# Decoder step on one core: first weight tile in two halves, early table load, squares summed on VectorE, another pair of banks for the third query tile

## The diff under test

- The first weight tile is loaded in two transfers, slices 0 to 3 behind the first two x transfers, slices 4 to 7 behind the fourth. Its high part and its low part are made in the same halves, with semaphores of their own for the first half, and TensorE waits for the second only ahead of slice 4.
- ScalarE runs a copy of one column into `rs` before it waits for any load.
- VectorE adds the eight slices of squares into the first, and TensorE multiplies that one slice by the ones, behind the second query tile instead of the first. The squares come later in ScalarE's order, behind the high part of the second weight tile.
- The third query tile goes to `pair[3]` and doesn't wait for an eviction.

```diff
--- before.py
+++ after.py
@@ -363,6 +363,8 @@
         raw_in = [sem(f"raw_loaded{r}") for r in range(RING)]
         hi_made = sem("weights_hi_made")
         lo_made = sem("weights_lo_made")
+        first_in, first_hi, first_lo = sem("first_half_loaded"), sem("first_half_hi"), sem("first_half_lo")
+        mix_sums, mix_summed = sem("mix_squares_step"), sem("mix_squares_summed")
         lo2_made = sem("later_weights_lo_made")
         tile_done = sem("tile_done")
         out_used = sem("out_used")
@@ -452,9 +454,12 @@
                         sp.wait_ge(lo_made, i * RING + (r - RING + 1))
                         load_tile(i, r)
 
-            for k in range(KT // 2):
+            load_x(0)
+            load_x(1)
+            sp.dma_start(w_raw[0][:, 0:KT // 2, :], wtiles[0][:, 0:KT // 2, :]).then_inc(first_in, 16)
+            for k in range(2, KT // 2):
                 load_x(k)
-            load_tile(0, 0)
+            sp.dma_start(w_raw[0][:, KT // 2:KT, :], wtiles[0][:, KT // 2:KT, :]).then_inc(raw_in[0], 16)
             for k in range(KT // 2, KT):
                 load_x(k)
             for r in range(1, RING):
@@ -591,7 +596,14 @@
                 nc.gpsimd.tensor_tensor(w_lo[r % RING][:, :, :], w_raw[r % RING][:, :, :],
                                         w_hi[r % RING][:, :, :].bitcast(F32), ALU.subtract).then_inc(lo_made, 1)
 
-            with pool.Fori(0, T_GB // RING) as i:
+            for half, made, done in ((0, first_hi, first_lo), (1, hi_made, lo_made)):
+                ks = slice(half * KT // 2, (half + 1) * KT // 2)
+                pool.wait_ge(made, 1)
+                nc.gpsimd.tensor_tensor(w_lo[0][:, ks, :], w_raw[0][:, ks, :], w_hi[0][:, ks, :].bitcast(F32),
+                                        ALU.subtract).then_inc(done, 1)
+            for r in range(1, RING):
+                low_part(0, r)
+            with pool.Fori(1, T_GB // RING) as i:
                 for r in range(RING):
                     low_part(i, r)
             for r in range(AHEAD):
@@ -669,9 +681,17 @@
             def project(i, t, hi, lo, before=None, after=None):
 
                 r, out = t % RING, pair[t % 2]
-                pe.wait_ge(lo_made, i * RING + (t + 1))
-                pe.wait_ge(out_used, i * RING + (t + 1))
+                if isinstance(i, int) and i == 0 and t == T_Q:
+                    pe.wait_ge(first_lo, 1)
+                else:
+                    pe.wait_ge(lo_made, i * RING + (t + 1))
+                if isinstance(i, int) and i == 0 and t == T_Q + 2:
+                    out = pair[3]
+                else:
+                    pe.wait_ge(out_used, i * RING + (t + 1))
                 for k in range(KT):
+                    if isinstance(i, int) and i == 0 and t == T_Q and k == KT // 2:
+                        pe.wait_ge(lo_made, 1)
                     if before is not None:
                         before(k)
                     for w, xs in ((w_hi, (hi, lo)), (w_lo, (hi,))):
@@ -704,8 +724,12 @@
 
             project(0, T_Q, XG_hi, XG_lo, before=lambda k: pe.wait_ge(xl_made, k + 1))
             pe.wait_ge(masks_made, 2)
-            sum_squares(0, pair[2], lambda k: sq_mix[:, k, :, :])
-            for t in range(T_Q + 1, T_Q + KT):
+            project(0, T_Q + 1, XG_hi, XG_lo)
+            pe.wait_ge(mix_summed, 1)
+            for a in range(2):
+                mm = nc.tensor.matmul(pair[2][:, 512 * a:512 * a + HALF], ones[:, :], sq_mix[:, 0, a, :], start=True, stop=True)
+            mm.then_inc(sq_used, KT)
+            for t in range(T_Q + 2, T_Q + KT):
                 project(0, t, XG_hi, XG_lo)
             pe.wait_ge(wg_lo_made, 1)
             for k in range(KT):
@@ -1085,17 +1109,23 @@
                                              tokens[:, ND:ND + NX].unsqueeze(1).broadcast_to([P, FOLD, NX]), ACT.Copy)
                     nc.scalar.activation(H_hi[:, k, :, :], ht[k % 2][:, :, :], ACT.Copy).then_inc(hh_made, 1)
 
+            act.wait_ge(masks_step, 9)
+            nc.scalar.activation(rs[:, 0, 0:1], eps_col[:, 0:1], ACT.Copy)
             act.wait_ge(vec_in, 16)
             for k in range(KT):
                 act.wait_ge(x_in[k], 16)
                 nc.scalar.activation(XG_hi[:, k, :, :], X[:, k, :, :], ACT.Copy,
                                      scale=vec[:, G_MIX, k:k + 1]).then_inc(xh_made, 1)
-                if k == KT // 2:
-                    weights_hi(0, 0)
+                if k == 1:
+                    act.wait_ge(first_in, 16)
+                    nc.scalar.activation(w_hi[0][:, 0:KT // 2, :], w_raw[0][:, 0:KT // 2, :], ACT.Copy).then_inc(first_hi, 1)
+                if k == KT // 2 - 1:
+                    act.wait_ge(raw_in[0], 16)
+                    nc.scalar.activation(w_hi[0][:, KT // 2:KT, :], w_raw[0][:, KT // 2:KT, :], ACT.Copy).then_inc(hi_made, 1)
+            weights_hi(0, 1)
             squares(X, range(KT // 2), lambda k: (x_in[k], 16), sq_mix)
-            weights_hi(0, 1)
+            weights_hi(0, 2)
             squares(X, range(KT // 2, KT), lambda k: (x_in[k], 16), sq_mix)
-            weights_hi(0, 2)
             std(0, 2)
             for t in range(T_Q, T_K):
                 weights_hi(0, t + AHEAD)
@@ -1414,10 +1444,17 @@
                 nc.vector.scalar_tensor_tensor(out=XG_lo[:, k, :, :], in0=X[:, k, :, :], scalar=vec[:, G_MIX, k:k + 1],
                                                in1=XG_hi[:, k, :, :].bitcast(F32), op0=ALU.mult,
                                                op1=ALU.subtract).then_inc(xl_made, 1)
+            for k in range(1, KT):
+                dve.wait_ge(sq_made, k + 1)
+                if k > 1:
+                    dve.wait_ge(mix_sums, k - 1)
+                nc.vector.tensor_tensor(sq_mix[:, 0, :, :], sq_mix[:, 0, :, :], sq_mix[:, k, :, :],
+                                        ALU.add).then_inc(mix_sums if k < KT - 1 else mix_summed, 1)
             inverse(0)
             for t in range(T_Q, T_K):
                 dve.wait_ge(tile_done, t + 1)
-                nc.vector.tensor_tensor(Q[:, t, :, :], pv[t % 2], rs[:, :, :], ALU.mult).then_inc(out_used, 1)
+                nc.vector.tensor_tensor(Q[:, t, :, :], pv[3 if t == T_Q + 2 else t % 2], rs[:, :, :],
+                                        ALU.mult).then_inc(out_used, 1)
                 for k in range(3 * (t - 1), min(KT, 3 * t)) if t else ():
                     split(X, G_MIX, 0, k)
                 if t == 4:
```

## The program it belongs to

```python
def rmsnorm(x, g):
    y = x32 * lax.rsqrt(jnp.mean(x32 * x32, axis=-1, keepdims=True) + EPS)
    return (y * g.astype(jnp.float32)).astype(x.dtype)

# layer:
#   h = rmsnorm(x, norm_mix)
#   q, k, v, o, gates, conv inputs, merge gates = split(h @ w_in)      # D_MODEL = 1024
#   mLSTM branch and short convolution, merged, projected and added to x
#   x += PEER(rmsnorm(x))      # product-key retrieval of 16384 experts
# final rmsnorm
```

## Baseline

| | |
|---|---|
| time, 3 runs | 2067.82 us median (2066.64 to 2074.22) |
| the profiled execution | 2073.28 us, span 2071.6 us |
| TensorE busy | 2020.1 us (98% of the span) |
| VectorE, ScalarE, GpSimd busy | 1429.7, 864.7, 924.8 us |
| mean granted TensorE clock | 0.993 of full |
| chain that ended last | PE 65%, DVE 19%, DMA 11%, POOL 2%, issue 1% |

### Its profile

One profiled execution on the slowest core, in us unless ns is written; L12 is line 12 of the kernel. 1 busy time (PEld: TensorE's weight loads), 2 busy tenths in 40 slices (PEclk: granted clock), 3 DMA queues, 4 the chain that ended last, 5 costly groups with the idle time before them and its releaser, 6 DMA issues.

```text
span 2071.6 us, 33162 instructions
## 1 busy us (share of the span) xinstructions
PE 2020.1 (98%) x12589; PEld 1882.1 (91%) x12589; DVE 1429.7 (69%) x2384; ACT 864.7 (42%) x1409; POOL 924.8 (45%) x541
## 2 busy tenths in 40 slices
PE   7999999999999999999999999999999999999998
PEld 7998799999999999999999999999988888888886
DVE  4403844343313369999997888876788888888886
ACT  4322421222233344455556766765333333333333
POOL 4432422343434333377775654654534444444440
PEclk9999999999999999999999999999999999999999
DMA  4220045422223322366779999999999999999994
GB/s 158 92 82 31 21 143 204 170 95 86 87 82 135 112 72 72 97 213 220 233 251 359 339 349 356 353 326 379 401 368 372 376 381 395 378 378 378 380 378 164
DMA packets 168126, 490.09 MB, mean 237 GB/s; under 512 B 17656, under 2 KB 58872, under 8 KB 166200
## 3 DMA queue, kind: packets, MB, share of 16 engines
q1 hardware_dynamic: 101176, 269.10, 36.3%
q0 software_dynamic: 46080, 167.79, 22.1%
q10 hardware_dynamic: 20736, 51.39, 6.3%
HBM read 426.11 MB, written 62.11 MB: 236 GB/s over the span
## 4 chain that ended last, share of the span: by engine, by line
PE 65%; DVE 19%; DMA 11%; POOL 2%; issue 1%; ACT 0%; DVEq 0%; ACTq 0%; POOLq 0%
PE pair L680 32%; PE pair L1004 26%; DMA erow<-in_urows,row_idx 8%; DVE erow L1856 4%; DMA erow<-in_urows,x_idx 3%; DVE o2a L1869 3%; DVE w_lo L1862 2%; DVE eq L1812 2%; POOL erow L651 2%; PE pair L854 1%; DVE eq L1810 1%; DVE pos L1783 1%; PE pair L897 1%; PE pair L788 1%; PE pair L760 1%
## 5 line engine op out<-in xcount | busy, mean ns | idle before, releaser
L591 POOL TENSOR_TENSOR w_lo<-w_raw,w_hi 128x1024 fp32r<-128x1024 f32 x160 | 404.3, 2534 | 528.5 <-ACT w_hi L1054 528.3
L968 PE MATMUL pair<-h_hi,w_hi 128*128 128x384 f32 x1024 | 357.8, 349 | 6.5 <-DVE w_lo L1862 4.2
L968 PE MATMUL pair<-h_lo,w_hi 128*128 128x384 f32 x1024 | 347.9, 340 | 0.0
L968 PE MATMUL pair<-h_hi,w_lo 128*128 128x384 f32 x1024 | 347.5, 339 | 0.0
L1054 ACT ACTIVATE w_hi<-w_raw 128x1024 fp32r<-128x1024 f32 x243 | 256.2, 1055 | 192.1 <-PE pair L680 118.7
L1004 PE MATMUL pair<-w_hi,p_hi 128*128 128x512 f32 x768 | 303.3, 395 | 2.5 <-DVE p_lo L1912 2.5
L1862 DVE TENSOR_TENSOR w_lo<-w_raw,w_hi 128x1024 fp32r<-128x1024 f32 x208 | 254.5, 1224 | 70.5 <-ACT w_hi L1362 64.4
L1004 PE MATMUL pair<-w_hi,p_lo 128*128 128x512 f32 x768 | 303.0, 395 | 0.0
L1004 PE MATMUL pair<-w_lo,p_hi 128*128 128x512 f32 x768 | 303.0, 395 | 0.0
L651 POOL DMA_INDIRECT erow<-in_urows,row_idx x128 | 220.7, 1724 | 180.2 <-DVE row_act L1856 160.7
L651 POOL DMA_INDIRECT erow<-in_vrows,row_idx x128 | 180.2, 1407 | 245.2 <-DVE y_tok L1899 229.2
(11 more groups left out here) (352 smaller groups left out, 3541.4 us busy)
## 6 DMA issues: line engine op xcount, KB each, us to landing
w_raw<-in_wtiles SPq DMA_DIRECT2D x368, 512.0 KB, 5.6
a_scratch<-a_ring ACTq DMA_DIRECT2D x128, 192.0 KB, 5.2
g_scratch<-g_st ACTq DMA_DIRECT2D x12, 2048.0 KB, 13.4
pg<-g_scratch SPq DMA_DIRECT2D x64, 384.0 KB, 9.3
pa<-a_scratch SPq DMA_DIRECT2D x64, 384.0 KB, 5.6
c_ring<-in_c0T SPq DMA_DIRECT2D x32, 256.0 KB, 2.8
o_cs<-cn_ring SPq DMA_DIRECT2D x32, 256.0 KB, 2.0
x_in<-in_x SPq DMA_DIRECT2D x8, 272.0 KB, 5.3
```

Source lines behind the costliest of these rows:

```text
L591: nc.gpsimd.tensor_tensor(w_lo[r % RING][:, :, :], w_raw[r % RING][:, :, :], w_hi[r % RING][:, :, :].bitcast(F32), ALU.subtract).then_inc( ...
L968: mm = nc.tensor.matmul(out[:, 0:ND], w[r][:, k, :], flat(x_part)[:, k, 0:ND], start=(k == 0 and w is w_hi and x_part is H_hi), stop=(k == ...
```

## On the chip

Run time went down by 0.51%.

The kernel takes 2059.07 us (median of 5 runs, 2056.58 to 2060.99), beside 2068.72 us for the kernel before (median of 5, 2066.64 to 2074.22). The ratio is 0.9949, with a 95% interval of 0.9932 to 0.9966: about 10.5 us less, between 7 and 14 us.

The account below looks back on a forecast made before the run. TensorE was taken to bound the first 40 us: a 5.8 us earlier start, less 1 us given back, plus 6.4 us of squares saved, about 11 us, gives 2067.8 - 11 = 2057 us, 2051 to 2063 in 8 of 10 cases.

Parts of the forecast that it names:

- TensorE bounds the stretch, so what starts it earlier or takes work from it moves everything: First 40 us: TensorE is the chain without a gap from its first product; starting earlier or doing less moves everything behind.
- The start, forecast at 7.8 us: TensorE's first matmul: claimed at about 7.8 us instead of 13.62, some 5.8 us earlier.
- The half tile was taken to land at about 6 us: Ahead of TensorE's start: half the first weight tile lands at about 6 us, high part 0.55, low part 1.2.
- The early table load, put as a link of the chain: Ahead of TensorE's start: a table load of 1.28 us in the releasing chain; loaded early, x0 and x1 cast by 5.8.
- One us given back ahead of the second tile: Second query tile: its weights are no longer hidden, it starts at about 17.4 us, giving back one of 5.8 us.
- The squares, 7.33 us to 0.92, 6.4 us less: Products of squares on TensorE: 32 matmuls taking 7.33 us become 4 taking 0.92, 6.4 us less.
- The sums done at 22.3 and costing nothing: VectorE's seven sums end at about 22.3 us, before the second query tile does at 23.4, and cost nothing.
- The fourth tile just finds its banks free: Fourth query tile, behind the third's end at 30.4 us: first query tiles leave their banks at about 29 and 30.
- The third tile's own banks: Third query tile: with banks of its own it starts at about 24.4 us instead of 35.7 and ends at 30.4.
- The size: Whole kernel: about 11 us of gain stays, 2067.8 to 2057 us, 2051 to 2063 in 8 of 10 cases.
- 0.5% (10.3 us): Whole kernel: the gain lies almost on this bound; chances faster 0.52, within it 0.44, slower 0.04.

## Review

### Why the prediction was right

**The main cause.** Before the change TensorE worked without a gap from its first matmul at 13.62 us on, and the change gives it 9.6 us: its first product of the gate weights starts at 62.17 instead of 71.79 us. The time of the whole kernel agrees (2059.07 against 2068.72 us, ratio 0.9949). Two gains make it up. With squares summed on VectorE, multiplied by ones once and the third tile in free banks, and nothing else, the gate products started 6.1 us earlier, and the kernel took 2062.03 us against 2071.17. With the split first tile and the early table load alone they started 4.3 us earlier (2066.81 us against 2071.17, an interval of the ratio that just reaches 1).

**TensorE bounds the stretch, so what starts it earlier or takes work from it moves everything: right for each part alone, not for both together.** With the early start alone, the whole lead of 4.6 us but for 0.3 us reached the gate products, through all eight tiles and without a wait. In the full change another chain ends last at 24.38 us: VectorE's sums wait for ScalarE's squares, and these stand behind the high part of the second weight tile, which waits for its transfer. In the four profiled executions with this order, the product with ones began 11.16 to 11.21 us behind the start of that high part (24.38 behind 13.21 in the changed kernel, 23.73 behind 12.57 in the earliest), wherever TensorE's own start lay between 8.22 and 9.12 us. A still earlier start would have gained nothing.

**The start, forecast at 7.8 us: it was 9.12, the term was mis-sized by 1.3 us.** The half tile was taken to land at about 6 us. ScalarE had cast the first two slices of x and then stood idle for 1.51 us until 7.09; the half tile's high and low part took 0.63 and 1.27 us, as forecast within 0.1 us. In two other executions of the same start the high part began at 6.1 to 6.2 us and TensorE at 8.15 and 8.22, so the landing of that transfer varies by about 1 us and decides it. The early table load, put as a link of the chain with its 1.28 us, is mostly slack: with the copy taken out TensorE started at 9.03 us.

**One us given back ahead of the second tile: it didn't come, and the position was right by luck.** The forecast had the second weight tile ready at about 17.4 us, though its own terms make 17.9 (14.5 + 1.04 + 2.35). Its low part was ready at 14.35 + 2.41 = 16.76 us, because ScalarE began the high part at 13.21, held by the transfer alone. TensorE ended the first tile at about 17.45, so it didn't wait. The second tile thus began at the forecast 17.4 by three misses that cancel: the start 1.3 us late, the first tile 0.3 us shorter than forecast, and the wait that didn't come. The first tile took 8.3 us, beside 8.74, because its first 4.9 us ran at the slow pace, 0.228 us per matmul instead of 0.125, as the first 5.4 us did in the kernel before. In two other executions, where this slow stretch was shorter, TensorE did wait there, for about 0.3 us.

**The squares, 7.33 us to 0.92, 6.4 us less: right.** With the squares part alone the product with ones took 0.93 us, and TensorE went from its first matmul to the gate products in 51.60 instead of 58.17 us. In the full change that stretch is 53.05 us, 5.1 us less, since the waits told next lie in it.

**The sums done at 22.3 and costing nothing: this step failed, by 2 us.** They ended at 24.34, and TensorE waited 0.77 us for them. Each sum of two SBUF slices takes 0.73 us, but two of the seven took 1.94 and 2.74 us. These two are those that were issued while GpSimd worked on a weight tile: 15.40 to 17.34 over GpSimd's 14.35 to 16.76, and 18.27 to 21.01 over its 17.49 to 20.42. Each ended 0.6 us behind GpSimd's instruction, as if it had only then begun. The other way round, GpSimd's second instruction was issued at 17.49, just behind a sum that ran from 17.44 to 18.18, and took 2.93 us instead of 2.41. With that second GpSimd instruction moved to VectorE, where it took 1.22 us, VectorE did more work and ended 1.4 us earlier (1.1 us of it beside the landing of the transfers), and the wait was 0.21 us.

The Trainium skill states this in "SBUF — State Buffer", section "Who interferes with whom": a VectorE instruction with two SBUF inputs contends with a GpSimd instruction that reads SBUF, through a shared port, and the one that comes second waits until the first is done. The trace agrees: 1.94 and 2.74 us instead of 0.73, ending behind GpSimd's instruction both times. By that rule the subtraction for the low part of x's normed slices waits as well, and it does, 2.92 us instead of 0.72 at 36.84 us, while GpSimd was busy from 36.68 to 39.18.

**The fourth tile just finds its banks free: right within 0.1 us, but a later tile didn't.** VectorE evicts the later query tiles behind three splits of the normed x. Two of these were held up by GpSimd in the way just told, and the seventh tile began at 49.89 only when the fifth had been evicted, at 49.75. With two splits per tile in place of three this wait was gone, and the stretch from the product with ones to the gate products was 0.48 us shorter.

**The third tile's own banks: needed, and worth more than the wait they save.** Put back into the first banks, with everything else kept, TensorE stood still for 5.24 us, from the product with ones to the first eviction, which needs the root and a reciprocal of 3.55 us. The record then shows a granted clock of 0.50, which is 1.2 GHz of 2.4, and a matmul every 0.228 us until about 36.3 us: 2.8 us more. The forecast had no such term, and needed none with the banks as they are. The gate products started at 69.60, and the kernel took 2066.44 us against 2071.17. So most of what the squares part gives on TensorE would be lost without free banks.

**The size.** 2057 us were forecast, between 2051 and 2063, and 2059.07 measured. About 11 us of gain were forecast (5.8 - 1 + 6.4 = 11.2); 9.6 us stand in the trace, and the ratio gives 10.5 us, with an interval of 7 to 14. By the forecast's own terms the gate products would have started at about 60.4 us (23.4 + 0.92 + 36.07), 1.8 us before 62.17. What it lacked is 1.0 us by which the product with ones came later, at 24.38 instead of 23.4, because of the sums; 0.48 us for the eviction ahead of the seventh tile; and 0.3 us for the restart behind the first of these waits and the 0.1 us at the fourth tile (37.31 us instead of 0.92 + 36.07, measured where the eviction came in time). The median's gain, 9.65 us, and that of the ratio lie on both sides of 0.5% (10.3 us), as was said of the forecast.

**What stays open.** The further 2.7 us between the two profiled spans lie behind the gate products, where unchanged code took 1991.1 to 1999.8 us in eight profiled executions. The granted clock goes with it (0.996 at the short end), but nothing was tried to set it.

### What to carry to other kernels

When TensorE is the chain from its first matmul on, look at what it does in place of real products, here 16 products with ones: pre-summing on an idle engine and a later place in the order are worth their full length, if the tile behind has banks that wait for nothing. Two such gains need not add up: read the chain again with both in place, since here the sums, and behind them a weight transfer, then came last and an earlier start of TensorE bought nothing more. Ahead of the first matmul, read which arrival ends last before shortening a link: the copy that loads the table early shortened one that was mostly waiting for a transfer. Before work goes to an idle VectorE, look at what GpSimd does in the same stretch, since a sum of 0.73 us can take 2.74.

### What the runs showed of the hardware

- A VectorE operation on two SBUF tiles, issued behind it, stands still while GpSimd's `tensor_tensor` runs: 1.94, 2.74 and 2.92 us instead of 0.72. The reciprocal with one input took 3.55 us at 26.36 to 29.91 although GpSimd was busy from 27.35, the same 3.55 us as in the kernel before, and the two evictions at 29.95, `tensor_tensor` with one input in PSUM, took 1.35 us together while GpSimd was busy until 32.11.
- Two idle stretches of 1.27 and 5.24 us with only four matmuls between them put TensorE back to the granted clock of 0.50, in the record between 26 and 27 us, while the second of them, from 25.50 on, was young; this cost 2.8 us beyond the wait. The idle stretch of 0.77 us, and those of 0.2 us, did not. At the very start the record reads 1.00 although the matmuls are 0.228 us apart, the pace that goes with 0.50 later: 272 columns in 0.228 us are 1.19 columns per ns. The Trainium skill, "TensorE: Matmul & The Clock Gate", Part 1, states the two levels of 1.2 and 2.4 GHz, the lower one after idleness, and that clock records can't be trusted fully; both agree with these rows.
- The same transfers in the same order let TensorE start at 8.15 to 9.12 us in different executions.
